# Recurrence by chunks out of PSUM, softplus ahead of the layers, first squares summed by VectorE, another order in the last V group

## The edit

- The softplus of both layers is made once, ahead of the layers, from an input of its own (`lam_in`).
- In the recurrent branch `ig` is left in its PSUM bank by ScalarE and multiplied by `xconv` from there, chunk by chunk. The square of `aa` is made by ScalarE into PSUM, the square root of each of the eight chunks goes to PSUM, and the scan and the products behind it are done chunk by chunk in two PSUM banks (5 and 7), each chunk of 288 columns. TensorE waits for the whole recurrence (`y_ready` of 2) before the section XB.
- The sample columns of the long convolution (`conv_samples("d")`) move from ahead of its taps into the merges of XC, and the taps are dealt out otherwise (4 instead of 6 ahead of XB).
- In the routing the comparisons, products and sums of `eq` are done in PSUM in pieces of 512.
- The first sum of squares is added up by VectorE and takes one matmul instead of eight.
- In the last V group the first two chunks take their first three slots before the last slot's low part is waited for, and ScalarE squares before it splits the next weights.

```diff
             @block.scalar
             def _(act):
+                act.wait_ge(softplus_arg, 1)
+                nc.scalar.activation(lru[:, 1, :], lru[:, 0, :], ACT.Exp, scale=-1.0).then_inc(softplus_exp, 1)
                 act.wait_ge(x_here, 16)
...
             @block.tensor
             def _(pe):
                 pe.wait_ge(setup_made, 1)
-                norm_sum(pe, 0, 0, KC).then_inc(sums, 1)
+                pe.wait_ge(square_sum, 1)
+                nc.tensor.matmul(bank[4][:, 0:T], ones[:, :], sq[:, 0, :], start=True, stop=True).then_inc(sums, 1)
...
-                    pe.wait_ge(extra_out, 20)
+                    pe.wait_ge(y_ready, 2)
                     branch("XB", "b")
...
+                    last_g = GROUPS["V"] - 1
+                    pe.wait_ge(c_low_out, NKEYS - 1)
+                    chunks = []
+                    for c0, wh, wl, _ in halves("V", last_g, 0):
+                        chunks.append((c0 // RING, wh, wl))
+                        last_blocks(c0 // RING, range(RING - 1), wh, wl)
                     pe.wait_ge(c_low_out, NKEYS)
-                    for s in range(RING):
+                    for c, wh, wl in chunks:
+                        last_blocks(c, (RING - 1,), wh, wl).then_inc(half_done, 1)
+                    for s in range(1, RING):
...
-                                    ins = A(ig[:, c, :], src, ACT.Sigmoid, bias=pcol("bi", c))
-                                ins.then_inc(extra_out, 1)
+                                    ins = A(src, src, ACT.Sigmoid, bias=pcol("bi", c))
+                                ins.then_inc(extra_out if s < 2 else ig_ready, 1)
...
                     def tanh_of(c0):
                         for c in (c0, c0 + 1):
                             act.wait_ge(lru_a, c + 1)
-                            last = A(rg[:, c, :], rg[:, c, :], ACT.Tanh, scale=lru[:, 7, c:c + 1])
-                        return last
+                            if c > 1:
+                                act.wait_ge(lru_ratio, c - 1)
+                            A(bank[5 + c % 2 * 2][:, 0:T], aa[:, c, :], ACT.Square)
+                            A(rg[:, c, :], rg[:, c, :], ACT.Tanh, scale=lru_scale[:, 1, bass.ds(layer * CC + c, 1)]).then_inc(lru_exp, 1)
...
                     for g in range(3):
                         for s in range(RING):
                             step("A", g, s, ua[:, 4 * g + s, :], following=WIDTH["XB"][:2] if g == 2 else (8, 8))
-                            if (g, s) == (0, 3):
-                                act.wait_ge(lru_ratio, 1)
-                                A(rg, rg, ACT.Sqrt).then_inc(lru_root, 1)
+                            c = 4 * g + s
+                            if c < CC:
+                                act.wait_ge(lru_ratio, CC)
+                                if c > 1:
+                                    act.wait_ge(scanned, c - 1)
+                                A(bank[5 + c % 2 * 2][:, 0:T], rg[:, c, :], ACT.Sqrt).then_inc(lru_root, 1)
...
-                    did(V.tensor_tensor(ig, ig, xconv, ALU.mult))
-                    settle()
-                    did(V.tensor_tensor(xconv, aa, aa, ALU.mult))
-                    settle()
-                    V.scalar_tensor_tensor(rg, xconv, 1.0, rg, ALU.add, ALU.mult).then_inc(lru_ratio, 1)
+                    for c in range(CC):
+                        dve.wait_ge(ig_ready, c + 1)
+                        V.tensor_tensor(ig[:, c, :], bank[4 + c % 4][:, 0:T], xconv[:, c, :], ALU.mult).then_inc(extra_out, 1)
+                    split(y_b, "b", y_ready)
+                    for c in range(CC):
+                        dve.wait_ge(lru_exp, c + 1)
+                        V.scalar_tensor_tensor(rg[:, c, :], lru_bank(c), 1.0, rg[:, c, :], ALU.add, ALU.mult)\
+                         .then_inc(lru_ratio, 1)
...
+                    for c in range(CC):
+                        state = lru_bank(c)
+                        by_seq_state = by_seq(state)
+                        dve.wait_ge(lru_root, c + 1)
+                        did(V.tensor_tensor(state, state, ig[:, c, :], ALU.mult))
+                        settle()
+                        did(V.tensor_tensor(by_seq_state[:, :, 0], by_seq_state[:, :, 0], h0a[:, c, :], ALU.add))
+                        settle()
+                        did(V.tensor_tensor_scan(state, aa[:, c, :], state, 0.0, ALU.mult, ALU.add))
+                        settle()
+                        did(V.tensor_copy(h_last[:, c, 0:1], state[:, TP - 1:TP]))
+                        did(V.tensor_copy(h_last[:, c, 1:1 + NB], by_seq_state[:, :, TS - 1]))
+                        settle()
+                        did(V.tensor_tensor(state, state, yg[:, c, :], ALU.mult))
+                        settle()
+                        did(V.tensor_copy(yc_high[:, c, :], state))
+                        settle()
+                        V.tensor_tensor(yc_low[:, c, :], state, yc_high[:, c, :].bitcast(F32), ALU.subtract)\
+                         .then_inc(scanned, 1)
+                    dve.wait_ge(scanned, CC)
+                    V.sem_inc(y_ready, 1)
...
-                    dve.wait_ge(lru_root, 1)
-                    did(V.tensor_tensor(ig, ig, rg, ALU.mult))
...
-                    did(V.tensor_tensor_scan(flat[0], flat[1], flat[2], 0.0, ALU.mult, ALU.add))
...
-                    did(V.tensor_tensor(rg, xconv, yg, ALU.mult))
-                    settle()
-                    split(rg, "c", y_ready)
...
-                            did_r(V.tensor_tensor(e3, posf[:, c, :].unsqueeze(2).to_broadcast([P, HK, TOPK]),
-                                                iota16[:, :].unsqueeze(1).to_broadcast([P, HK, TOPK]), ALU.is_equal))
+                        iota16_here = bank[7][:, 0:TOPK]
+                        for n in range(0, 8, 2):
+                            for q in (n, n + 1):
+                                c, h = q // 4, q % 4 * 2
+                                e3 = bank[4 + q % 2][:, :].rearrange("p (s j) -> p s j", j=TOPK)
+                                did_r(V.tensor_tensor(e3, posf[:, c, h * TOPK:(h + 2) * TOPK].unsqueeze(2)
+                                                      .to_broadcast([P, 2 * TOPK, TOPK]),
+                                                      iota16_here.unsqueeze(1).to_broadcast([P, 2 * TOPK, TOPK]), ALU.is_equal))
...
```

More of the change, by code:

```diff
@@ L200, in build @@
         ident = keep("ident", [P])
+        lam = keep("lam", [DEPTH * CC])
+        lru_scale = keep("lru_scale", [2, DEPTH * CC])
         iota16 = keep("iota16", [TOPK])
@@ L253, in build @@
         h0a = place("h0a", o_stat + 2 * T + 136, [CC, NB])
-        lru = place("lru", o_stat + 2 * T + 200, [8, CC])
+        lru = place("lru", 0, [6, DEPTH * CC])
         x = place("x", o_res, [KC, T])
@@ L285, in build @@
         first_in, rest_in, par_in = sem("first_in"), sem("rest_in"), sem("par_in")
-        x_here = sem("x_here")
+        x_here, lam_here = sem("x_here"), sem("lam_here")
         setup_loaded, setup_made = sem("setup_loaded"), sem("setup_made")
@@ L296, in build @@
         ext_loaded, padded = sem("ext_loaded"), sem("padded")
+        square_sum = sem("square_sum")
         squared, sums, rooted, normed = (sem(n) for n in ("squared", "sums", "rooted", "normed"))
@@ L397, in _ @@
             def _(sp):
+                sp.dma_start(lam[:, :], lam_in).then_inc(lam_here, 16)
                 sp.dma_start(x[:, :, :], x_in.rearrange("p (k t) -> p k t", k=KC)).then_inc(x_here, 16)
@@ L421, in _ @@
                 pe.wait_ge(setup_made, 1)
-                norm_sum(pe, 0, 0, KC).then_inc(sums, 1)
+                pe.wait_ge(square_sum, 1)
+                nc.tensor.matmul(bank[4][:, 0:T], ones[:, :], sq[:, 0, :], start=True, stop=True).then_inc(sums, 1)
             @block.vector
             def _(dve):
-                inverse_root(dve, Steps(dve, v_step), 1)
+                V = nc.vector
+                steps = Steps(dve, v_step)
+                did, settle = steps.did, steps.settle
@@ new lines, in _ @@
+                dve.wait_ge(lam_here, 16)
+                did(V.tensor_scalar(lru[:, 0, :], lam[:, :], -1.0, None, ALU.mult))
+                settle()
+                V.tensor_tensor(lru[:, 0, :], lru[:, 0, :], lam[:, :], ALU.max).then_inc(softplus_arg, 1)
+                dve.wait_ge(softplus_exp, 1)
+                did(V.tensor_scalar(lru[:, 2, :], lru[:, 1, :], 2.0, None, ALU.add))
+                settle()
+                did(V.reciprocal(lru[:, 2, :], lru[:, 2, :]))
+                settle()
@@ new lines, in _ @@
+                did(V.tensor_tensor(lru[:, 3, :], lru[:, 1, :], lru[:, 2, :], ALU.mult))
+                settle()
+                did(V.tensor_tensor(lru[:, 4, :], lru[:, 3, :], lru[:, 3, :], ALU.mult))
+                settle()
+                did(V.tensor_scalar(lru[:, 5, :], lru[:, 4, :], 2.0 / 17, 2.0 / 15, ALU.mult, ALU.add))
+                for k in (13, 11, 9, 7, 5, 3, 1):
+                    settle()
```

(165 more changed lines are left out.)

52 lines of the change are left out of this document (4 added, 48 removed).

## The computation

```python
def rglru_mixer(u, conv_buf, h0, w_conv, b_conv, w_a, b_a, w_i, b_i, lam):
    xc, yg = jnp.split(u, 2, axis=-1)
    xconv = causal_dwconv(concat(conv_buf, xc), w_conv) + b_conv
    r  = sigmoid(einsum(xconv, w_a) + b_a)
    ig = sigmoid(einsum(xconv, w_i) + b_i)
    log_a = -LRU_C * r * softplus(-lam)
    a  = exp(log_a)
    bx = sqrt(-expm1(2.0 * log_a)) * (ig * xconv)
    h_t = a_t * h_{t-1} + bx_t          # for every t
    return hs * gelu(yg)

def peer_ffn(xn, wq, keys, u_tab, v_tab):
    ... # top 16 of each half of the keys, top 16 of their sums
    i1 = take_along_axis(si[:, :, 0], pos // PEER_TOPK)
    i2 = take_along_axis(si[:, :, 1], pos %  PEER_TOPK)
    ...
    return sum_k gate * gelu(u_tab[expert] . x) * v_tab[expert]

x = x + token_mixer(rmsnorm(x));  x = x + peer_ffn(rmsnorm(x))   # per layer
```

## Where the time went without the edit

| | |
|---|---|
| time, median of 3 runs | 2753.41 us (2750.89 to 2754.13) |
| the profiled execution: time / span | 2754.37 us / 2752.4 us |
| granted TensorE clock, mean of the span | 0.987 |
| busy: TensorE / weight loads | 2622.4 us (95%) / 2595.9 us (94%) |
| busy: VectorE / ScalarE / GpSimd | 1528.8 us (56%) / 1440.4 us (52%) / 2061.5 us (75%) |
| GpSimd's low parts of the weights (line 535) | 1498 instructions, 1374 ns on the mean |

### Its profile

One profiled execution on the slowest core, in us unless ns is written; L12 is line 12 of the kernel. 1 busy time (PEld: TensorE's weight loads), 2 busy tenths in 40 slices (PEclk: granted clock), 3 DMA queues, 4 the chain that ended last, 5 costly groups with the idle time before them and its releaser, 6 DMA issues. The chain is left out here.

```text
span 2752.4 us, 58845 instructions
## 1 busy us (share of the span) xinstructions
PE 2622.4 (95%) x19546; PEld 2595.9 (94%) x19546; DVE 1528.8 (56%) x3227; ACT 1440.4 (52%) x2969; POOL 2061.5 (75%) x1528
## 2 busy tenths in 40 slices
PE   6889989999999999999988899899999999999997
PEld 6889989999999999999888899899999999999997
DVE  4686231997377833333356862339954787333333
ACT  4655554444666554555446545444446665455553
POOL 5788667999655688888758886669986556888885
PEclk8999999999999999999989999999999999999999
DMA  4445644445433455555444455545444334555553
GB/s 160 134 134 170 163 147 150 151 154 159 138 115 115 129 163 165 183 163 166 139 141 142 130 162 154 164 138 160 152 154 132 118 115 133 165 167 179 166 166 128
DMA packets 126216, 410.66 MB, mean 149 GB/s; under 512 B 20016, under 2 KB 24496, under 8 KB 125360
## 3 DMA queue, kind: packets, MB, share of 16 engines
q1 hardware_dynamic: 120160, 403.38, 47.1%
q10 hardware_dynamic: 5968, 6.22, 1.0%
HBM read 403.32 MB, written 6.22 MB: 149 GB/s over the span
## 5 line engine op out<-in xcount | busy, mean ns | idle before, releaser
L535 POOL TENSOR_TENSOR w_low<-raw,w_high 128x512 fp32r<-128x512 f32 x1498 | 2044.4, 1374 | 648.7 <-ACT w_high L810 445.5
L810 ACT ACTIVATE w_high<-raw 128x512 fp32r<-128x512 f32 x1298 | 816.2, 632 | 1059.2 <-PE bank L572 1047.6
L570 PE MATMUL bank<-xn_high,w_high 128*128 128x288 f32 x3456 | 1049.4, 304 | 89.5 <-POOL w_low L535 58.8
L571 PE MATMUL bank<-xn_low,w_high 128*128 128x288 f32 x3456 | 1027.8, 297 | 0.0
L572 PE MATMUL bank<-xn_high,w_low 128*128 128x288 f32 x3456 | 1023.9, 296 | 0.0
L570 PEld LDWEIGHTS bank<-xn_high,w_high 128*128 128x128 f32 x3456 | 656.6, 190 | 103.1 <-POOL w_low L535 67.8
L572 PEld LDWEIGHTS bank<-xn_high,w_low 128*128 128x128 f32 x3456 | 658.3, 190 | 0.0
L571 PEld LDWEIGHTS bank<-xn_low,w_high 128*128 128x128 f32 x3456 | 657.8, 190 | 0.2
L570 PE MATMUL bank<-c_hi,w_high 128*128 128x288 f32 x2048 | 604.5, 295 | 4.7 <-DVE c_lo L1525 4.7
L572 PE MATMUL bank<-c_hi,w_low 128*128 128x288 f32 x2048 | 604.2, 295 | 0.0
L571 PE MATMUL bank<-c_lo,w_high 128*128 128x288 f32 x2048 | 603.6, 295 | 0.0
(11 more groups left out here) (233 smaller groups left out, 2433.9 us busy)
## 6 DMA issues: line engine op xcount, KB each, us to landing
raw<-w_u SPq DMA_DIRECT2D x256, 512.0 KB, 3.5
raw<-w_v SPq DMA_DIRECT2D x256, 512.0 KB, 3.5
raw<-w_in_t SPq DMA_DIRECT2D x136, 512.0 KB, 3.5
raw<-w_q SPq DMA_DIRECT2D x32, 512.0 KB, 3.5
raw<-w_ab SPq DMA_DIRECT2D x32, 256.0 KB, 3.1
raw<-w_c SPq DMA_DIRECT2D x16, 512.0 KB, 3.6
raw<-w_out_t SPq DMA_DIRECT2D x16, 512.0 KB, 3.7
raw<-w_first SPq DMA_DIRECT2D x12, 512.0 KB, 3.6
```

Of the source, the lines that this page charges most:

```text
L535: nc.gpsimd.tensor_tensor(w_low[slot][:, :, :], raw[s][:, 4 * half:4 * half + 4, :], w_high[slot][:, :, :].bitcast(F32), ALU.subtract)\
L570: nc.tensor.matmul(out, high, m_high, start=start, stop=False)
L571: nc.tensor.matmul(out, high, m_low, start=False, stop=False)
L810: A(w_high[2 * (s % 2) + half][:, :, :], raw[s][:, 4 * half:4 * half + 4, :], ACT.Copy)\
```

## Timing with the edit

Run time went down by 2.3%.

The kernel after takes 2689.92 us (median of 4, 2685.49 to 2694.28) against 2753.77 us (median of 4): a ratio of 0.9769, with a 95% interval of 0.975 to 0.9787, or 64 us less. Forecast were 2724 us, in a range of 2710 to 2742.

A forecast was written before the change was run, and what follows sets the result against it. The prediction took TensorE to bound the kernel almost everywhere, with gains only where it is starved. Its terms, 20 + 9 + 4 - 4 = 29 us, took 2753.77 us to 2724, with 2710 to 2742 holding it 8 times in 10.

The forecast's parts named there:

- Softplus gives nothing: Softplus made once ahead of the layers: no gain, since VectorE waits 17.91 us behind it for ScalarE.
- starves TensorE for 5.9 us a layer: Routing: TensorE lacks low parts for 5.9 us a layer; largest SBUF operations to PSUM gain about 4.5, 9 in all.
- Sections D and A: 10 us gained and 2 lost a layer: Beside the recurrence: faster GpSimd low parts gain 10 us a layer, 20 in all; ScalarE's added squares cost 4 in all.
- the 2 us charged for ScalarE's squares: Section D: eight added squares on an already full ScalarE, 3.1 us a layer, charged at 2, 4 in all.
- With one operand of VectorE's big operations in PSUM I expect GpSimd back near its mean: Recurrence beside section A: low parts fall from 1.83 and 2.08 us towards 1374 ns, TensorE at its own pace.
- The last V group 4 us: Last V group: its wait of 2.4 us goes for the most part, 4 us in all.
- the start even: Kernel start: no net gain, one matmul for eight but a chain of additions ahead of it.
- The wait before XB: Ahead of XB: 7 us chunks would end some 18 us late, giving about 2780 us; chance of slower 0.04.
- the 3 to 4 forecast: VectorE's recurrence: a chunk of seven passes takes 3 to 4 us and ends before XB asks for it.

## Afterwards

### Why the prediction was wrong

The direction and the two places named (the recurrence beside section A, the routing) were right; the gain was 64 us where 29 were forecast. The main cause of the gain: TensorE got its low parts of the weights late in three places of each layer, because ScalarE or GpSimd, which make them, were held up. Without that, the first half of section C is 7.7 and 7.9 us shorter in the two layers, the stretch from S to the end of A 13.5 and 13.5 us, and the U groups under the routing 11.3 and 11.3 us: 65 of the 69 us between the two profiled executions.

*"Softplus gives nothing: VectorE waits 17.91 us behind it for ScalarE."* This step failed outright, and 15.6 us were missing for it. It weighed the work that VectorE does for the softplus and not the Exp on ScalarE, which the change takes out of section C. There ScalarE waited 7.14 us for the Exp's argument, with the next weights unsplit behind it; TensorE waited 5.2 us and then worked at half its clock (0.51 granted from 62 to 67 us, 1.00 in the kernel after). With nothing but that Exp moved behind the next group, the first half of C fell from 30.4 to 22.7 us in the kernel before, and the whole kernel by 10.6 us.

*The routing "starves TensorE for 5.9 us a layer", of which 4.5 would go.* The mechanism was right and the size was off. The stretch taken, 530 to 660 us, holds two of the routing's three turns; the third, behind 660 us, has another 2.9 us, 8.8 in all. All of it went, not three quarters, and the section gained 11.3 us. The 8.8 us count only idle time behind the end of a matmul; measured from one matmul's start to the next, the pauses in that stretch of the trace add up to 11.1 us before and to nothing in after, which is the gain. With the pieces of 512 put back into SBUF the kernel took 2700.1 us, 10.2 more than after, and the section 237.9 us: the shorter pieces alone give 4.2 of the 11.3 us, the operands in PSUM the rest.

*Sections D and A: 10 us gained and 2 lost a layer.* The rows gave 9.3 us for A (44.6 less 35.3; the 9.4 is a slip) and some 4 for D, of which 10 were taken; 13.5 were measured from S to the end of A, so the 13.3 of the rows held as they stood. Of the 2 us charged for ScalarE's squares 1.5 can be seen: the first four results of D come over 11.2 us instead of 9.7, though no run shows that the squares are the reason. The rest of D is 4.4 us shorter.

*"With one operand of VectorE's big operations in PSUM I expect GpSimd back near its mean."* GpSimd did come back (1.27 to 1.29 us for a low part), but the runs give the two halves of the change different parts. Short passes are enough to free GpSimd: with the chunks back in SBUF, and ScalarE made not to wait for them, section A still took 34.7 us; with the long passes of the kernel before cut into eight in SBUF, A fell from 44.6 to 37 and 39 us. What PSUM does is to keep VectorE itself fast. In SBUF the short passes wait for GpSimd: a chunk of the recurrence took 8.0 us beside low parts instead of 3.1, TensorE waited 12.8 us for its end, and the kernel took 2715.5 us. Short passes alone made the kernel before 22.7 us slower. So short passes in SBUF only moved the loss; the gain came with both. No run has the long passes with an operand in PSUM, so whether PSUM alone would have freed GpSimd is open.

The Trainium skill, "SBUF — State Buffer", section "Who interferes with whom", has it that a VectorE instruction with two inputs in SBUF and a GpSimd instruction that reads SBUF shut each other out for a whole instruction, whoever comes first, and that one SBUF input does not, outside the two-port modes that copies and casts, among others, can enter. The traces agree: 1.83 to 2.08 us for a low part beside long passes, 1.50 us for a product beside low parts where it takes 0.46 with GpSimd idle, and 1.29 and 0.47 us side by side when one operand is in PSUM. Copies and casts with their one input in SBUF were held too: 1.01 us instead of 0.16 for a copy of 8 elements, 1.29 to 1.40 us instead of 0.31 for a cast of 288.

*The last V group 4 us, the start even.* 0.4 and 1.8 us were measured for V in the two layers; the first norm's scaling began 0.2 us earlier. The wait before XB that was named as the strongest way to a slower kernel did not come in after: a chunk took 3.1 us, within the 3 to 4 forecast. With the chunks in SBUF it did come, with 4.1 us, and with 12.8 us where ScalarE did not wait for them.

### What to carry to other kernels

Where two engines feed the one that bounds the kernel, look in each stretch for what holds the feeders up, and follow every instruction that a change moves on every engine: the largest single miss here was an Exp of 8 columns that waited in the wrong place of ScalarE's order. Where VectorE and GpSimd work out of SBUF side by side, ask who waits for whom: in this kernel passes over 2304 columns held GpSimd (a low part took 1.83 to 2.08 us instead of 1.29), passes over 288 columns were mostly held themselves (1.50 us instead of 0.46), and short passes with an operand in PSUM left both free. Read a wait over the whole stage, and look at the granted clock right behind it: the wait of 5.2 us in C cost 7.7 us.

### What the runs showed that was not expected

How much a short pass can lose: beside GpSimd's low parts, a copy of 8 elements in SBUF took 1.01 us, against 0.16 us out of PSUM and also 0.16 us in SBUF once GpSimd stood idle; and a product over 2304 columns 2.56 us in one piece against 9.64 us in eight.

A stall can make another stage faster: while ScalarE stood still in section C of the kernel before, GpSimd had no low parts to make, and VectorE's pooling had its argument for the softplus ready at 59.6 us (one of its passes of 32 columns took 1.30 us at 47.8 us and 0.18 us at 53.4 us, after GpSimd had fallen idle). With the Exp moved and that stall gone, the same pooling ended at 67.7 us.
